# Dense gates of a PEER layer: the one-hot planes of i as products of a high and a low digit, sixteen tokens to an operation

## The chip, the cores and the metric

One core of one Trainium2 chip runs the whole program. The metric is the device time of one execution in microseconds. The five engines are called TensorE (PE in the rows, its weight loads PEld), VectorE (DVE), ScalarE (ACT), GpSimd (POOL) and SyncE (SP, which only issues DMAs here); a "q" behind a name is the engine's sequencer.

## The reference

An encoder layer over 1280 tokens (a prompt of 1024 and a sample of 256) of width 1024: a token mixer (gated linear attention and a Fourier branch), a norm, a product-key expert layer (PEER), a gate of its own, a norm. The part that matters is PEER. Each of 8 heads scores 128 + 128 half keys, takes the best 16 of either half, and of their 256 sums the best 16; each of these 16 names an expert `i*128 + j` of 16384 and has a softmax share g. So a token has 128 triples (i, j, g), and

```python
u = peer_u[idx]
a = jax.nn.gelu(jnp.einsum('td,ted->te', xb, u).astype(f32), approximate=False)
w = (g * a).astype(xb.dtype)
return jnp.einsum('te,ted->td', w, peer_v[idx])
```

## The kernel before, in words

The kernel treats the last 4 tiles of 128 tokens by fetching expert rows, and the first 6 tiles (ND = 768 tokens) densely: for these it works out the gates of all 16384 experts, most of them zero. That is the job of `dense_gates`, a stage between barriers: `best_pairs` ends before it, `experts` starts after it, and each stage ends in a barrier of all engines.

For one token the gates are a 128 x 128 matrix, G[j, i] = sum over the 128 triples of g where the triple names (i, j). The triples lie on the 128 partitions, so G is one matrix product: a one-hot plane hot_j[triple, j] as weights, and hot_g[triple, i], which is the one-hot of i times g, as the moving operand. g is split in two f16 halves g_hi and g_lo, so each token has two matmuls of 128 x 128 into one PSUM tile, 1536 in all.

VectorE makes the planes (lines 1768 to 1790). A plane is a comparison of a constant row of numbers with the token's i or j. Eight tokens (OCT) go together; in memory the token is the inner index, and for the planes of i two neighbouring key numbers (TWICE) are innermost, with i, g_hi and g_lo stored twice for it. A round of eight tokens is four operations of 1024 elements a partition: hot_i (line 1781), hot_j (1784), hot_g from g_hi (1787) and from g_lo (1788). hot_j and hot_g have a ring of 4 rounds. The operations that read hot_i wait for i_ok; the round ends with a wait of VectorE for its own last operation (hot_ok), since the next hot_i overwrites what it reads.

TensorE (lines 1792 to 1806) takes 4 tokens to a group (QUAD, 8 matmuls), waits for the round's planes (hot_ok) and, from the fifth group, until ScalarE has emptied the PSUM bank it is about to write (ev); there are four banks. Since tokens are the inner index, a token's weights lie 16 bytes apart, and its moving operand comes in pairs of two every 32 bytes. ScalarE (line 1817) copies each group, 512 elements a partition, into `out`, reordered so that the experts stage finds four i together. `out` has two halves of 32 tokens; SyncE stores each to DRAM (gate_scratch, line 1761) when full, and ScalarE waits for that store before it writes the half again.

A body is 64 tokens: 8 rounds, 16 groups, 2 stores. The first body is written out, the other eleven are a loop on each engine. Ahead of it SyncE loads the row of numbers (`row`, line 1753) and four tiles of h that only the experts stage uses; VectorE waits for the row and copies it out eight times over (lines 1770 and 1771). The order on each engine is the order written; there is no planner.

Of the kernel before, what the change touches and what calls it, by code (L numbers as in the profile page):

```python
# [32 lines left out]
P = 128  # L33
# [11 lines left out]
PH, NKEYS, TOPK, HALF = 8, 128, 16, 128  # L45
# [6 lines left out]
ND = DT * P  # L52
# [9 lines left out]
TWICE = 2  # L62
# [1653 lines left out]
def dense_gates(nc, A, R):  # L1716
# [3 lines left out]
    with ExitStack() as c:  # L1720
        sb = lambda n, s, d: c.enter_context(nc.sbuf_tensor(n, s, d))
        sem = R.semaphore
        OCT, RING, HALF_T, QUAD = 8, 4, 32, 4
        PAIRED = NKEYS // TWICE
        BODY = 2 * HALF_T
        row = sb("g_row", [P, NKEYS], f32)
        iota, iota_2 = sb("g_iota", [P, NKEYS, OCT], f16), sb("g_iota_2", [P, PAIRED, OCT, TWICE], f16)
        hot_i, hot_j = sb("g_hot_i", [P, PAIRED, OCT, TWICE], f16), sb("g_hot_j", [P, RING, NKEYS, OCT], f16)
        hot_g = sb("g_hot_g", [P, RING, 2, PAIRED, OCT, TWICE], f16)
        out = sb("g_out", [P, 2, N_GROUPS, HALF_T, I_GROUP], f32)  # L1730
        ps = c.enter_context(nc.psum_tensor("g_ps", [P, 4, QUAD, NKEYS], f32))
        iota_ok, i_ok, hot_ok, mm, ev = [sem("g_" + n) for n in "iota_ok i_ok hot_ok mm ev".split()]
# [5 lines left out]
        NQ, NO = BODY // QUAD, BODY // OCT  # L1738
# [13 lines left out]
        def _(sp):  # L1752
# [12 lines left out]

        @block.vector
        def _(dve):
            dve.wait_ge(consts, consts_all)
            for t in range(OCT):
                dve.tensor_copy(iota_2[:, :, t], row[:].rearrange("p (n c) -> p n c", c=TWICE))  # L1770
            dve.tensor_copy(iota[:], row[:].rearrange("p (n a) -> p n a", a=1).to_broadcast([P, NKEYS, OCT])
                            ).then_inc(iota_ok, 1)
            dve.wait_ge(iota_ok, 1)

            def body(n, turn, first):
                for o in range(NO):
# [12 lines left out]
                    dve.wait_ge(hot_ok, NO * n + o + 1)
            bodies(dve, body)  # L1790

        @block.tensor
        def _(pe):
            def body(n, turn, first):
                for q in range(NQ):
                    o, s = q // 2, (NO * turn + q // 2) % RING
                    if not first or q >= 4:
                        pe.wait_ge(ev, NQ * n + q - 3)
                    if q % 2 == 0:
                        pe.wait_ge(hot_ok, NO * n + o + 1)  # L1800
                    for u in range(QUAD):
                        t = QUAD * (q % 2) + u
# [572 lines left out]
```

## Time and profile before

| | us |
|---|---|
| timed runs, median of 3 | 3943.43 (3941.0 to 3948.16) |
| span of the profiled execution (first to last instruction; its own time is given by this span alone) | 3940.0 |
| PE busy in it | 3465.3 (88%) |
| DVE busy | 3008.8 (76%) |
| ACT busy | 1501.9 (38%) |
| POOL busy | 869.9 (22%) |

The shares are means over stages that are bound by different things, so they say little of one stage; the stage in question is some 270 us of the span. Positions such as 1526.04 are microseconds from the span's start. A matmul's recorded length holds its way through the array, and following matmuls overlap, so a rate of TensorE is read from starts. The granted clock (PEclk) is 1.00 at 2.4 GHz and 0.50 at 1.2 GHz. An operation's length on VectorE likewise runs some 0.08 us past the start of the one behind it.

### The profile page before, as it was taken

The numbers are of one execution on the slowest core, as the hardware profiler recorded it, in microseconds if no ns is written. First come the engines' busy times: TensorE is split into PE (matmuls) and PEld (weight loads), VectorE is DVE, ScalarE is ACT, GpSimd is POOL, SyncE is SP. The second block draws the span as 40 slices with busy tenths as digits, with TensorE's granted clock in tenths as the row PEclk, the third lists the DMA queues.
The fourth block names the chain that finished last, engine by engine and source line by source line (L and its number), as shares of the span: only waits on it lengthen the run. The fifth ranks groups of instructions, "written<-read, shape, count | busy, mean of one in ns | idle before, by whom it ended". The sixth has DMA issues, their size and how long they took to land.

```text
span 3940.0 us, 59042 instructions
## 1 busy us (share of the span) xinstructions
PE 3465.3 (88%) x19562; PEld 1930.4 (49%) x19562; DVE 3008.8 (76%) x5573; ACT 1501.9 (38%) x2654; POOL 869.9 (22%) x943
## 2 busy tenths in 40 slices
PE   7986679988899486875999999999999999999995
PEld 3545435544465244763454545454545555454543
DVE  3445335545599798995888988888888898888888
ACT  3742334433233343443333333333333333333342
POOL 1210012220011010001233333333332233333333
PEclk9986689999899796557999999999999999999998
DMA  7750268772110103667989989998989898989885
GB/s 263 281 214 14 106 240 273 271 240 100 60 42 24 68 1 100 196 195 283 346 332 356 346 344 346 350 353 342 349 343 363 341 365 334 363 339 361 342 343 192
DMA packets 284839, 996.94 MB, mean 253 GB/s; under 512 B 21008, under 2 KB 124240, under 8 KB 217552
## 3 DMA queue, kind: packets, MB, share of 16 engines
q0 software_dynamic: 110592, 671.14, 45.4%
q1 hardware_dynamic: 174160, 324.66, 22.7%
q8 instruction: 52, 0.85, 0.1%
q14 instruction: 35, 0.29, 0.0%
HBM read 860.45 MB, written 135.27 MB: 253 GB/s over the span
## 4 chain that ended last, share of the span: by engine, by line
PE 22%; DMA 13%; DVE 13%; issue 6%; ACT 1%; DVEq 0%; POOL 0%; POOLq 0%; SPq 0%; ACTq 0%
DMA x_rows<-in_peer_uv,x_index 12%; DVE acc L2055 6%; PE x_ps_a L2196 4%; PE x_ps_a L2191 4%; PE x_ps_a L2192 4%; PE x_ps_v L128 3%; PE x_ps_v L130 3%; PE x_ps_v L129 3%; DVE x_rows L2079 3%; DVE acc L2061 1%; DVE x_w L2092 1%; DVE x_w_lo L2098 1%; DMA x_gate_st<-gate_scratch 1%; ACT x_w L1998 0%; ACT x_w_hi L2004 0%
## 5 line engine op out<-in xcount | busy, mean ns | idle before, releaser
L1950 POOL DMA_INDIRECT x_rows<-in_peer_uv,x_index x512 | 577.5, 1128 | 1082.6 <-DVE acc L2055 947.3
L2055 DVE SCALAR_TENSOR_TENSOR acc<-x_rows,x_share,acc 128x1024 f32<-128x1024 f32 x512 | 655.3, 1280 | 0.0
L128 PE MATMUL x_ps_v<-x_v,x_w_hi 128*128 128x512 f16 x1536 | 588.4, 383 | 74.2 <-DVE acc L2061 74.2
L2191 PE MATMUL x_ps_a<-h_hi,x_u_hi 128*128 128x256 f16 (+1 forms) x2048 | 621.2, 327 | 23.5 <-ACT x_u_hi L1966 16.0
L2192 PE MATMUL x_ps_a<-h_lo,x_u_hi 128*128 128x256 f16 (+1 forms) x2048 | 621.0, 327 | 0.0
L130 PE MATMUL x_ps_v<-x_v,x_w_lo 128*128 128x512 f16 x1536 | 587.7, 383 | 0.0
L129 PE MATMUL x_ps_v<-x_v,x_w_hi 128*128 128x512 f16 x1536 | 587.6, 383 | 0.0
L1986 ACT ACTIVATE x_dots<-x_dots 128x1 f32<-128x1 f32 x512 | 103.6, 202 | 968.6 <-DVE x_dots L2079 968.6
L2079 DVE CUSTOM_DVE_ANT_0 x_rows<-h_lo,x_rows 128x1024 f32<-128x1024 f32 x256 | 312.4, 1220 | 86.4 <-DMA x_rows<-in_peer_uv,x_index 85.9
L2196 PE MATMUL x_ps_a<-h_hi,x_u_lo 128*128 128x256 f16 (+1 forms) x2048 | 375.5, 326 | 0.0
L2079 DVE CUSTOM_DVE_ANT_0 x_rows<-h_hi,x_rows 128x1024 f32<-128x1024 f32 x256 | 312.5, 1221 | 22.6 <-DMA x_rows<-in_peer_uv,x_index 21.7
L128 PEld LDWEIGHTS x_ps_v<-x_v,x_w_hi 128*128 128x128 f16 x1536 | 151.4, 99 | 268.0 <-DVE acc L2061 90.4
L2191 PEld LDWEIGHTS x_ps_a<-h_hi,x_u_hi 128*128 128x128 f16 x2048 | 200.9, 98 | 161.7 <-ACT x_u_hi L1966 16.2
L2192 PEld LDWEIGHTS x_ps_a<-h_lo,x_u_hi 128*128 128x128 f16 x2048 | 200.9, 98 | 136.4 <-issue 0.8
L2196 PEld LDWEIGHTS x_ps_a<-h_hi,x_u_lo 128*128 128x128 f16 x2048 | 200.8, 98 | 132.9
L1803 PE MATMUL g_ps<-g_hot_g,g_hot_j 128*128 128x128 f16 x768 | 195.0, 306 | 61.0 <-DVE g_hot_g L1788 61.0
L2092 DVE TENSOR_TENSOR x_w<-x_w,x_gate 128x512 f32<-128x512 f32 (+1 forms) x256 | 141.8, 554 | 133.0 <-ACT x_w L1998 132.0
L130 PEld LDWEIGHTS x_ps_v<-x_v,x_w_lo 128*128 128x128 f16 x1536 | 151.5, 99 | 185.0 <-issue 6.7
L129 PEld LDWEIGHTS x_ps_v<-x_v,x_w_hi 128*128 128x128 f16 x1536 | 151.5, 99 | 177.3 <-issue 6.2
L2061 DVE SCALAR_TENSOR_TENSOR acc<-x_ps_v,acc 128x1024 f32<-128x1024 f32 x192 | 233.6, 1217 | 0.0
L1948 POOL COPY x_index<-expert 128x4 uint32 (+1 forms) x128 | 64.1, 500 | 638.4 <-DVE acc L2055 361.7
L1975 ACT ACTIVATE x_gate<-x_gate_st 128x1024 f32<-128x1024 f32 x96 | 200.0, 2083 | 10.4 <-DMA x_gate_st<-gate_scratch 7.3
(332 smaller groups left out, 6585.8 us busy)
## 6 DMA issues: line engine op xcount, KB each, us to landing
x_u_st<-in_peer_u_t SPq DMA_DIRECT2D x128, 512.0 KB, 7.1
x_v<-v_scratch SPq DMA_DIRECT2D x128, 512.0 KB, 9.0
gate_scratch<-g_out SPq DMA_DIRECT2D x24, 2048.0 KB, 8.7
x_gate_st<-gate_scratch SPq DMA_DIRECT2D x96, 512.0 KB, 6.7
m_v_st<-in_peer_v POOLq DMA_DIRECT2D x72, 512.0 KB, 5.6
v_scratch<-m_v_out POOLq DMA_DIRECT2D x72, 512.0 KB, 4.4
p_v_st<-in_peer_v POOLq DMA_DIRECT2D x46, 512.0 KB, 8.7
v_scratch<-p_v_out POOLq DMA_DIRECT2D x46, 512.0 KB, 7.0
```

What stands on the lines that cost most here:

```text
L128: pe.matmul(out, lhs_hi, rhs_hi, start=first, stop=False)
L129: pe.matmul(out, lhs_hi, rhs_lo, start=False, stop=False)
L130: return pe.matmul(out, lhs_lo, rhs_hi, start=False, stop=last)
L1803: pe.matmul(ps[:, q % 4, u], hot_j[:, s, :, t], hot_g[:, s, 0, :, t], start=True, stop=False)
L1950: pool.indirect_dma_start(rows[:, m % RING], None, uv_all, bass.IndirectOffsetOnAxis(ap=index[:, tile % 2, m % PER_TILE:m % PER_TILE + 1], ...
L1975: act.activation(gate[:, :, t0:t0 + PIECE], gate_st[:].rearrange("p t e -> p e t"), ACT.Copy).then_inc(gate_ok, 1)
L2055: dve.scalar_tensor_tensor(R.acc[:, DT + tile], rows[:, r, D:2 * D], share[:, s:s + 1], R.acc[:, DT + tile], ALU.mult, ALU.add).then_inc(v ...
L2061: dve.scalar_tensor_tensor(R.acc[:, t], ps_v[:, slot], 1 / (VSCALE * GSCALE), R.acc[:, t], ALU.mult, ALU.add).then_inc(added, 1)
L2079: dve.tensor_tensor_reduce(out=rows[:, k % RING, 0:D].rearrange("p (k c) -> p k c", k=KO), in0=h_rows(R, tile), in1=rows[:, k % RING, 0:D] ...
L2191: pe.matmul(out, u_hi[:, e, ko], R.h_hi[:, ko, t], start=ko == 0, stop=False)
L2192: pe.matmul(out, u_hi[:, e, ko], R.h_lo[:, ko, t], start=False, stop=False)
L2196: last = pe.matmul(out, u_lo[:, e, ko], R.h_hi[:, ko, t], start=False, stop=ko == KO - 1)
```

## The change

Sixteen tokens (LOT) take the place of eight in one operation; the ring keeps 4 places, each twice as large. The planes of i are no longer compared with 128 numbers. i is split once, for all 768 tokens, into i_high (a multiple of 8, by adding a number so large that an f32 keeps multiples of 8 only) and i_low (0 to 7). Once per body of 64 tokens, `digits` makes 16 planes of the high digit, 8 of the low one, and multiplies the low planes by g_hi and by g_lo (`share`). hot_g of a lot is then one product for either half: high planes times shared low planes, each repeated along the other's index. hot_j is made as before, over 2048 elements. VectorE's wait for its own last product stands at the head of each looped body, no longer behind each round; its waits for TensorE, and TensorE's for a lot, come once per sixteen tokens. ScalarE's and SyncE's lines are untouched.

```diff
-        OCT, RING, HALF_T, QUAD = 8, 4, 32, 4
+        LOT, RING, HALF_T, QUAD = 16, 4, 32, 4
         PAIRED = NKEYS // TWICE
         BODY = 2 * HALF_T
+        LOW = 8
+        HIGH = NKEYS // LOW
+        BIG = 1.5 * 2.0 ** 23 * LOW
...
+        rounded = sb("g_rounded", [P, ND * TWICE], f32)
+        i_high, i_low = sb("g_i_high", [P, ND * TWICE], f16), sb("g_i_low", [P, ND * TWICE], f16)
+        is_high = sb("g_is_high", [P, HIGH, BODY * TWICE], f16)
+        is_low = sb("g_is_low", [P, LOW // TWICE, BODY * TWICE], f16)
+        share = sb("g_share", [P, 2, LOW // TWICE, BODY * TWICE], f16)
+        hot_j = sb("g_hot_j", [P, RING, NKEYS, LOT], f16)
+        hot_g = sb("g_hot_g", [P, RING, 2, PAIRED, LOT, TWICE], f16)
...
+            every_i = R.i[:].rearrange("p t c -> p (t c)")
+            dve.tensor_scalar(rounded[:], every_i, (LOW - 1) / 2, BIG, ALU.subtract, ALU.add).then_inc(rounded_ok, 1)
             dve.wait_ge(consts, consts_all)
-            for t in range(OCT):
-                dve.tensor_copy(iota_2[:, :, t], row[:].rearrange("p (n c) -> p n c", c=TWICE))
-            dve.tensor_copy(iota[:], row[:].rearrange("p (n a) -> p n a", a=1).to_broadcast([P, NKEYS, OCT])
-                            ).then_inc(iota_ok, 1)
-            dve.wait_ge(iota_ok, 1)
+            dve.tensor_copy(iota[:], row[:].rearrange("p (n a) -> p n a", a=1).to_broadcast([P, NKEYS, LOT]))
+            dve.wait_ge(rounded_ok, 1)
+            dve.tensor_scalar(i_high[:], rounded[:], BIG, None, ALU.subtract).then_inc(rounded_ok, 1)
+            dve.tensor_copy(iota_high[:], row[:, 0:NKEYS:LOW].rearrange("p (n a) -> p n a", a=1).to_broadcast(
+                [P, HIGH, BODY * TWICE]))
+            dve.wait_ge(rounded_ok, 2)
+            dve.tensor_tensor(i_low[:], every_i, i_high[:], ALU.subtract)
+            dve.tensor_copy(iota_low[:], row[:, 0:LOW].rearrange("p (n a c) -> p n a c", a=1, c=TWICE).to_broadcast(
+                [P, LOW // TWICE, BODY, TWICE])).then_inc(digits_ok, 1)
+            dve.wait_ge(digits_ok, 1)
+
+            def across(ap, n):
+                return ap.rearrange("p (a t) -> p a t", a=1).to_broadcast([P, n, BODY * TWICE])
+
+            def digits(n):
+                both = bass.ds(BODY * TWICE * n, BODY * TWICE)
+                toks = bass.ds(BODY * n, BODY)
+                dve.tensor_tensor(is_low[:], iota_low[:].rearrange("p n t c -> p n (t c)"),
+                                  across(i_low[:, both], LOW // TWICE), ALU.is_equal).then_inc(low_ok, 1)
+                dve.tensor_tensor(is_high[:], iota_high[:], across(i_high[:, both], HIGH), ALU.is_equal)
+                dve.wait_ge(low_ok, n + 1)
+                for part, g in enumerate((R.g_hi, R.g_lo)):
+                    last = dve.tensor_tensor(share[:, part], is_low[:],
+                                             across(g[:, toks].rearrange("p t c -> p (t c)"), LOW // TWICE), ALU.mult)
+                last.then_inc(share_ok, 1)
...
+                if not first:
+                    dve.wait_ge(hot_ok, NO * n)
+                digits(n)
                 for o in range(NO):
...
-                    dve.tensor_tensor(flat(hot_i[:]), flat(iota_2[:]), each(R.i[:, toks]), ALU.is_equal).then_inc(i_ok, 1)
...
                     dve.tensor_tensor(hot_j[:, s], iota[:], R.j[:, toks].rearrange("p (a t) -> p a t", a=1).to_broadcast(
-                        [P, NKEYS, OCT]), ALU.is_equal)
-                    dve.wait_ge(i_ok, NO * n + o + 1)
-                    dve.tensor_tensor(flat(hot_g[:, s, 0]), flat(hot_i[:]), each(R.g_hi[:, toks]), ALU.mult)
-                    dve.tensor_tensor(flat(hot_g[:, s, 1]), flat(hot_i[:]), each(R.g_lo[:, toks]), ALU.mult).then_inc(hot_ok, 1)
-                    dve.wait_ge(hot_ok, NO * n + o + 1)
+                        [P, NKEYS, LOT]), ALU.is_equal)
+                    if o == 0:
+                        dve.wait_ge(share_ok, n + 1)
+                    high = is_high[:, :, cols].rearrange("p (n a) t -> p n a t", a=1).to_broadcast(shape)
+                    for part in range(2):
+                        low = share[:, part, :, cols].rearrange("p (a n) t -> p a n t", a=1).to_broadcast(shape)
+                        out_g = hot_g[:, s, part].rearrange("p (n m) t c -> p n m (t c)", n=HIGH)
+                        last = dve.tensor_tensor(out_g, high, low, ALU.mult)
+                    last.then_inc(hot_ok, 1)
```

## Rows read from the trace of the kernel before

**Rows 1.** Stretches: start:end, us, busy us (instructions) of PE, PEld, DVE, ACT, POOL; PEclk, DMA share, GB/s
```profile
1524.20:1526.04 1.84, 0.00 (x0) 0.00 (x0) 1.78 (x10) 0.00 (x0) 0.00 (x0) 0.50 0.78 220
1526.04:1782.70 256.66, 204.19 (x1520) 178.84 (x1520) 239.75 (x384) 113.67 (x190) 0.00 (x0) 0.50 0.68 192
1785.60:1795.30 9.70, 0.00 (x0) 0.00 (x0) 0.00 (x0) 0.00 (x0) 0.00 (x0) 0.50 0.76 216
```
**Rows 2.** Groups of 1526:1787: xcount | busy us, mean ns | idle before <-releaser
```profile
L1817 ACT ACTIVATE g_out<-g_ps 128x512 f32<-128x512 f32 x192 | 115.1, 599 | 163.0 <-PE g_ps L1804 163.0
...
L1781 DVE TENSOR_TENSOR g_hot_i<-g_iota,i 128x1024 f16<-128x1024 f16 x96 | 66.5, 692 | 16.9 <-DVE g_hot_g L1788 16.7
L1784 DVE TENSOR_TENSOR g_hot_j<-g_iota,j 128x1024 f16<-128x1024 f16 x96 | 65.7, 684 | 0.0
...
L1788 DVE TENSOR_TENSOR g_hot_g<-g_hot_i,g_lo 128x1024 f16<-128x1024 f16 x96 | 65.7, 684 | 0.0
```
**Rows 3.** Who waited for whom, 1520:1800: us in total, times, longest
```profile
POOL x_index L1948 <- POOLq L408: 276.7, 1, 276.7
ACT g_out L1817 <- PE g_ps L1804: 163.0, 192, 22.3
...
PE g_ps L1803 <- DVE g_hot_g L1788: 61.0, 96, 10.9
DVE g_hot_i L1781 <- DVE g_hot_g L1788: 16.7, 88, 0.5
```
**Rows 4.** VectorE in order of time, stage start: start us, us, line, operation [idle before <-releaser]
```profile
1524.23 1.18 DVE L1770 CAST g_iota<-g_row 128x128 f16<-128x128 f32 x8 [6.25 <-DMA g_row<-in_iota]
1525.32 0.68 DVE L1771 CAST g_iota<-g_row 128x1024 f16<-128x1024 f32 x1
1526.04 0.69 DVE L1781 TENSOR_TENSOR g_hot_i<-g_iota,i 128x1024 f16<-128x1024 f16 x1
1526.64 0.68 DVE L1784 TENSOR_TENSOR g_hot_j<-g_iota,j 128x1024 f16<-128x1024 f16 x1
```
**Rows 5.** VectorE in order of time, round starts in the loop
```profile
1648.52 0.69 DVE L1781 TENSOR_TENSOR g_hot_i<-g_iota,i 128x1024 f16<-128x1024 f16 x1 [0.15 <-DVE g_hot_g L1788]
...
1651.17 0.69 DVE L1781 TENSOR_TENSOR g_hot_i<-g_iota,i 128x1024 f16<-128x1024 f16 x1 [0.15 <-DVE g_hot_g L1788]
...
1654.12 0.69 DVE L1781 TENSOR_TENSOR g_hot_i<-g_iota,i 128x1024 f16<-128x1024 f16 x1 [0.45 <-DVE g_hot_g L1788]
```
**Rows 6.** TensorE in order of time: first and last of a round's 16 matmuls
```profile
1651.08 0.33 PE L1803 MATMUL g_ps<-g_hot_g,g_hot_j 128*128 128x128 f16 x1 [0.49 <-DVE g_hot_g L1788]
...
1652.93 0.30 PE L1804 MATMUL g_ps<-g_hot_g,g_hot_j 128*128 128x128 f16 x1
```
**Rows 7.** VectorE in order of time, other stages: larger operations
```profile
1509.38 2.29 DVE L1584 TENSOR_TENSOR b_hits_iota<-b_place,b_hits_iota 128x4096 f16<-128x4096 f16 x1 [0.17 <-DVE b_place L1573]
1511.59 0.28 DVE L1586 TENSOR_REDUCE b_den<-b_ex 128x8 f32<-128x128 f32 x1
...
546.92 2.29 DVE L1014 SCALAR_TENSOR_TENSOR m_w_lo<-m_w_st,m_w_hi 128x2048 f16<-128x2048 f32 x1 [3.22 <-ACT m_w_hi L975]
...
1299.25 1.68 DVE L1607 TENSOR_TENSOR b_jump<-top_i 128x2400 f16<-128x2400 f16 x1
```
**Rows 8.** TensorE before the stage, in order of time (last 0.31 us long), and two stretches
```profile
1514.32 2.85 PE L1690 MATMUL b_ps<-b_hits_iota,b_unit 128*128 128x128 f16 x25 [10.84 <-DVE b_hits_iota L1589]
...
1514.30:1517.20 2.90, 2.88 (x28) 2.88 (x29) 1.70 (x4) 0.00 (x0) 0.95 (x1) 0.50 0.00 0
1517.20:1520.60 3.40, 0.45 (x7) 0.27 (x5) 0.29 (x1) 0.00 (x0) 1.40 (x1) 1.00 0.05 5
```
**Rows 9.** In order of time: VectorE's and ScalarE's last operations of the stage
```profile
1782.05 0.68 DVE L1788 TENSOR_TENSOR g_hot_g<-g_hot_i,g_lo 128x1024 f16<-128x1024 f16 x1
...
1784.98 0.60 ACT L1817 ACTIVATE g_out<-g_ps 128x512 f32<-128x512 f32 x1 [0.38 <-PE g_ps L1804]
```
**Rows 10.** DMA issues of the page: xcount, KB each, us from issue to landing
```profile
gate_scratch<-g_out SPq DMA_DIRECT2D x24, 2048.0 KB, 8.7
```

More of the change, by code:

```diff
@@ L1722, in dense_gates @@
         sem = R.semaphore
-        OCT, RING, HALF_T, QUAD = 8, 4, 32, 4
+        LOT, RING, HALF_T, QUAD = 16, 4, 32, 4
         PAIRED = NKEYS // TWICE
         BODY = 2 * HALF_T
+        LOW = 8
+        HIGH = NKEYS // LOW
+        BIG = 1.5 * 2.0 ** 23 * LOW
         row = sb("g_row", [P, NKEYS], f32)
-        iota, iota_2 = sb("g_iota", [P, NKEYS, OCT], f16), sb("g_iota_2", [P, PAIRED, OCT, TWICE], f16)
-        hot_i, hot_j = sb("g_hot_i", [P, PAIRED, OCT, TWICE], f16), sb("g_hot_j", [P, RING, NKEYS, OCT], f16)
-        hot_g = sb("g_hot_g", [P, RING, 2, PAIRED, OCT, TWICE], f16)
+        iota = sb("g_iota", [P, NKEYS, LOT], f16)
+        iota_high = sb("g_iota_high", [P, HIGH, BODY * TWICE], f16)
+        iota_low = sb("g_iota_low", [P, LOW // TWICE, BODY, TWICE], f16)
+        rounded = sb("g_rounded", [P, ND * TWICE], f32)
[5 more added lines that the diff above has]
+        hot_g = sb("g_hot_g", [P, RING, 2, PAIRED, LOT, TWICE], f16)
         out = sb("g_out", [P, 2, N_GROUPS, HALF_T, I_GROUP], f32)
         ps = c.enter_context(nc.psum_tensor("g_ps", [P, 4, QUAD, NKEYS], f32))
-        iota_ok, i_ok, hot_ok, mm, ev = [sem("g_" + n) for n in "iota_ok i_ok hot_ok mm ev".split()]
+        rounded_ok, digits_ok, low_ok, share_ok, hot_ok, mm, ev = [sem("g_" + n) for n in
+            "rounded_ok digits_ok low_ok share_ok hot_ok mm ev".split()]
         stored = [sem("g_stored0"), sem("g_stored1")]
@@ L1737, in dense_gates @@
         block = c.enter_context(nc.Block())
-        NQ, NO = BODY // QUAD, BODY // OCT
+        NQ, NO = BODY // QUAD, BODY // LOT
+        EACH = LOT // QUAD
         TURNS = 1
@@ L1775, in body @@
             def body(n, turn, first):
+                if not first:
+                    dve.wait_ge(hot_ok, NO * n)
+                digits(n)
                 for o in range(NO):
                     s = (NO * turn + o) % RING
-                    toks = bass.ds(BODY * n + OCT * o, OCT)
-                    each = lambda ap: ap.rearrange("p (a t) c -> p a (t c)", a=1).to_broadcast([P, PAIRED, OCT * TWICE])
-                    flat = lambda ap: ap.rearrange("p n t c -> p n (t c)")
-                    dve.tensor_tensor(flat(hot_i[:]), flat(iota_2[:]), each(R.i[:, toks]), ALU.is_equal).then_inc(i_ok, 1)
+                    toks = bass.ds(BODY * n + LOT * o, LOT)
+                    cols = slice(LOT * TWICE * o, LOT * TWICE * (o + 1))
+                    shape = [P, HIGH, LOW // TWICE, LOT * TWICE]
@@ L1782, in body @@
                     if not first or o >= RING:
-                        dve.wait_ge(mm, 2 * (NO * n + o - RING + 1))
+                        dve.wait_ge(mm, EACH * (NO * n + o - RING + 1))
                     dve.tensor_tensor(hot_j[:, s], iota[:], R.j[:, toks].rearrange("p (a t) -> p a t", a=1).to_broadcast(
-                        [P, NKEYS, OCT]), ALU.is_equal)
-                    dve.wait_ge(i_ok, NO * n + o + 1)
-                    dve.tensor_tensor(flat(hot_g[:, s, 0]), flat(hot_i[:]), each(R.g_hi[:, toks]), ALU.mult)
@@ L1795, in body @@
                 for q in range(NQ):
-                    o, s = q // 2, (NO * turn + q // 2) % RING
+                    o, s = q // EACH, (NO * turn + q // EACH) % RING
                     if not first or q >= 4:
                         pe.wait_ge(ev, NQ * n + q - 3)
-                    if q % 2 == 0:
+                    if q % EACH == 0:
                         pe.wait_ge(hot_ok, NO * n + o + 1)
                     for u in range(QUAD):
-                        t = QUAD * (q % 2) + u
+                        t = QUAD * (q % EACH) + u
                         pe.matmul(ps[:, q % 4, u], hot_j[:, s, :, t], hot_g[:, s, 0, :, t], start=True, stop=False)
```

## The prediction

> **What bounds the kernel now.** I read the stretches of the dense-gate stage first, then its groups by line, then who waits for whom, then single instructions in order of time. The stage runs alone: it begins at 1524.2 when VectorE leaves the wait for the iota row, VectorE works until 1782.7, TensorE and ScalarE finish at 1785.6, and the last store and the hand-over last until 1795.3 [rows 1]. GpSimd stands still for the whole of it, 276.7 us, at the barrier into the experts stage [rows 3], so whatever the stage loses or gains at its end moves the rest of the kernel with it.
>
> Inside, VectorE sets the pace. Its four lines (three stand in the rows, the fourth, L1787, is as L1788) hold 4 x 96 instructions of about 0.68 us [rows 2] and run one behind the other: their starts are 0.60 us apart [rows 4], then comes a wait for VectorE's own last result; eight tokens take 2.65 us in the loop and 2.95 us across the loop's end [rows 5]. ScalarE waited 163.0 us for TensorE, TensorE 61.0 us for VectorE, and VectorE for nothing but its own last product, 16.7 us [rows 3]. TensorE is no far second, though. It is granted half its clock (1.2 GHz) throughout [rows 1], and 16 matmuls start over 1.85 us, 0.123 us apart [rows 6]: about 1.97 us of each 2.65.
>
> **The change, VectorE.** Its two-byte operations take two elements a cycle: 0.60 us from start to start at 1024 elements [rows 4], and 2.21 us at 4096 [rows 7]. So an element costs (2.21 - 0.60)/3072 = 0.524 ns, 2048 elements take 1.137 us and 512 take 0.332 us.
>
> Removed: per 64 tokens eight rounds of four operations. By the single instructions, from the first at 1526.04 to the end of the last at 1782.05 + 0.60 [rows 4, 9], VectorE takes 256.6 us for its 96 rounds.
>
> Added: per 64 tokens once is_low (512 elements, 0.332), is_high (2048, 1.137) and two shares (512 each, 0.664) = 2.13 us; four lots of one hot_j and two products (2048 each), 12 x 1.137 = 13.64 us. Together 15.8 us. The plane comparison of i and seven of eight waits for VectorE's own products go; what stays is the one at the head of a looped body with the loop's branch, 2.95 - 4 x 0.60 = 0.55 us, eleven times. The new waits on low_ok and share_ok each have a 1.14 us operation between writer and reader (is_high, hot_j), which covers them; uncovered they would cost some 0.1 us each, 2.4 us in all. The sum is 12 x 15.8 + 11 x 0.55 = 195.6 us: 61.0 less.
>
> Setup: before, 1.81 us from the row's arrival to the first plane [rows 4]. After, behind the row: iota (2048, f32 to f16; the 1024 case took 0.68, so 1.13), i_high (1536: 0.87, at one element a cycle 1.67), iota_high (2048: 1.13), i_low (1536: 0.87), iota_low (512: 0.34) and one wait, 4.5 us: 2.7 more. `rounded` is issued ahead of the wait for the row and lies in VectorE's 6.25 us of idleness there [rows 4]; without that cover it would cost at most 1.7 us.
>
> **TensorE, ScalarE, the stores.** The matmuls, their sizes and their count stay; their operands stand twice as far apart, hot_j's columns 32 bytes instead of 16, hot_g's pairs 64 instead of 32. What that costs is not in the trace. Matmuls of this size on contiguous planes at half clock started (2.85 - 0.31)/24 = 0.106 us apart [rows 8], so the present spacing costs 0.016 us a matmul, or the engines beside it do. Bounds: nothing more, or as much again (0.138 us). I take nothing, being nearest the 0.123 of the stage's own rows, where hot_j's spacing already parts every element from the next.
>
> The Trainium skill, Advanced Engine Details and Errata, section Memory Cachelines, says that an access pays when it opens another 16-byte line: the columns of hot_j open one each already, so by this rule the wider spacing costs nothing, and the sum stays; read as a price that grows with distance, TensorE would need 0.138 us, which is rival B. Here the trace has only the one spacing to show, 0.123 us.
>
> At 0.122 us, 32 matmuls take 3.92 us against 3.41 us of VectorE for a lot, but the digits give TensorE 2.13 us to catch up: 15.7 us per 64 tokens against VectorE's 16.3. So VectorE still ends last, by 4%, and lots wait in the ring of four rather than VectorE for them. TensorE now works nearly without a gap, and a stretch of that kind (2.9 us of contiguous matmuls) was followed by a grant of the full 2.4 GHz [rows 8], while the stage's bursts of 1.97 in 2.65 us were not [rows 1]. I expect part of the stage at 2.4 GHz; it changes only the tail.
>
> Tail: before, 1785.58 - 1782.65 = 2.9 us from VectorE's end to ScalarE's end, of which 1.97 are matmuls [rows 9]. After, the last lot has 32 matmuls, 3.92 us at half clock, and TensorE is up to 1.5 us behind: 6.4 us, 3.5 more; at full clock perhaps 0.3 more. I take 2.0.
>
> Stores keep number and size: 2 MB land in 8.7 us [rows 10], a half body now comes every 8.2 us instead of 10.7. A half of `out` must be filled, stored and freed within one body of 16.3 us; ScalarE needs 8 x 0.60 = 4.8 us at least [rows 2], so a landing of up to about 11 us is hidden.
>
> Net: -61.0 + 2.7 + 2.0 = -56.3 us. The profiled execution has a span of 3940.0 us, 3.4 under the median of the timed runs, 3943.43; so 3884 in the span and 3887 timed. Other stages hold the same instructions.
>
> **The rivals.**
>
> A, the forecast: VectorE bounds the stage at about 16.3 us per 64 tokens, 3887. Its own range, from a tail of nothing and half the loop waits to 1x casts and uncovered waits, is 3880 to 3896.
>
> B, TensorE becomes the bound because wider spacing makes its reads dearer. It decides from (205.0 - 11)/1536 = 0.126 us a matmul, 205.0 (4.5 + 195.6 + 4.9) being the forecast stage from the row's arrival to ScalarE's end and 11 TensorE's wait for the first lot plus the last evacuation. At 0.138 the stage takes 11 + 1536 x 0.138 = 223 us: 3943 - (261.4 - 223) = 3905. For it: the margin is 4%. Against it: nothing in the matmuls grows, and a busier TensorE may get its full clock.
>
> C, slower: the products fall out of the two-per-cycle rate, because both operands now repeat in the middle or at the outside of a three-level pattern. At one element a cycle 2048 elements took 2.29 us [rows 7], some 2.21 from start to start, 1.07 more than I count, over 96 products 103 us: 3990. It passes the kernel of before from 53 such products on (56.3/1.07). Against it: the present operations also read repeated rows, of 8 and 16 elements, at the fast rate [rows 2]. For it: none of them repeats a level between two others. A milder form has a row: 2400 elements in rows of 15 took 1.68 us [rows 7], 0.70 ns an element all in, so 1.43 us for 2048 where I count 1.22 from start to end: 0.21 us each, 20 us for 96: 3907.
>
> D, the stores bound the stage: they used 0.68 of the DMA engines [rows 1] and will want 0.89. If a landing grows to 12.5 us, the cycle is 4.8 + 12.5 + 0.3 = 17.6 us, 1.3 us a body over A, 15 us: 3902. Against it: one store is a busy time of 0.68 x 256.6/24 = 7.3 us, still under 8.2.
>
> **How the numbers follow.** A 0.73, B 0.09, D 0.06, C in full 0.05, C in the mild form 0.05, none of these 0.02. The time is A's, 3887. The range holds A, most of B and D: 3878 to 3906. Less than 0.2% (7.9 us) can't be told from no change here. Faster holds A, B, D and mild C, 0.93; I give 0.92. Slower is C in full and a little of the rest, 0.06; the same 0.02.
>
> **What the next profile would show.** Right: 96 products and 48 hot_j of about 1.22 us each, starts 1.14 apart; is_high 12 times 1.22, the 512 forms about 0.42; the first experts load some 56 us earlier, at about 1739; TensorE still waiting for hot_g, though less than the 61.0 us. Wrong: products near 2.3 us (C) or 1.4 (C, mild); VectorE idle ahead of hot_j for the matmuls, with matmuls 0.126 us or more apart (B); ScalarE idle for gate_scratch (D); a granted clock above 0.5 with no change of VectorE's pace would bear out that the clock only touches the tail.

## The result, and the profile after

The changed kernel took 3879.1 us (median of 4 runs, 3871.14 to 3882.68) beside 3945.8 us of the kernel before (3941.0 to 3957.1): a ratio of 0.9827, 95% interval 0.9803 to 0.9852. On the 3943.43 us that the forecast started from this is 3875.2 us: 68 us less, where 56 were forecast. The median itself lies inside the range, that ratio on the forecast's own base just outside its low end. The same kernel timed twice more gave 0.9848 [0.9834, 0.9862] and 0.9858 [0.9843, 0.9873]; so the gain is some 56 to 68 us, and part of the first figure may be chance. One of its four runs of the kernel before, 3957.1 us, lies 9 us above the next; without it the median there is the 3943.43 that the forecast started from.

The page of the profiled execution (its own time 3878.46 us): span, busy time by engine, the row of the granted clock, and the stores' queue (count, KB, us from issue to landing).

```profile
span 3876.8 us, 58426 instructions
...
PE 3428.7 (88%) x19562; PEld 1919.1 (50%) x19562; DVE 2962.3 (76%) x5378; ACT 1501.6 (39%) x2654; POOL 881.2 (23%) x943
...
PEclk9986689998899698888999999999999999999998
...
gate_scratch<-g_out SPq DMA_DIRECT2D x24, 2048.0 KB, 8.8
```

The stage's groups (count | busy us, mean ns of one | idle before, and what ended it), beside [rows 2]:

```profile
L1844 PE MATMUL g_ps<-g_hot_g,g_hot_j 128*128 128x128 f16 x768 | 176.7, 292 | 28.8 <-DVE g_hot_g L1829 28.8
...
L1858 ACT ACTIVATE g_out<-g_ps 128x512 f32<-128x512 f32 x192 | 115.6, 602 | 102.0 <-PE g_ps L1845 95.3 <-DMA gate_scratch<-g_out 6.5
L1829 DVE TENSOR_TENSOR g_hot_g<-g_is_high,g_share 128x2048 f16<-128x2048 f16 x96 | 113.1, 1221 | 0.0
...
L1821 DVE TENSOR_TENSOR g_hot_j<-g_iota,j 128x2048 f16<-128x2048 f16 x48 | 58.6, 1220 | 0.0
...
L1803 DVE TENSOR_TENSOR g_is_high<-g_iota_high,g_i_high 128x2048 f16<-128x2048 f16 x12 | 14.6, 1218 | 0.0
```

Four lines of VectorE with 96 instructions of 0.68 us each have become 96 products, 48 planes of j and 12 planes of the high digit, each 1.22 us for twice the elements, and 36 small operations of 0.42. Once the row has landed VectorE waits for no other engine; the products cost what the comparisons cost, so the repeated levels keep the fast rate. The waits in the stage (total, times, longest), beside [rows 3]:

```profile
POOL x_index L1989 <- POOLq L408: 216.4, 1, 216.4
ACT g_out L1858 <- PE g_ps L1845: 95.3, 185, 27.3
...
PE g_ps L1844 <- DVE g_hot_g L1829: 28.8, 12, 16.0
...
ACT g_out L1858 <- DMA gate_scratch<-g_out: 6.5, 4, 1.9
```

GpSimd's wait for the end of the stage is 60.3 us shorter. TensorE still waits for VectorE's planes, 28.8 us, of which 16.0 at the start: VectorE is still the bound, by less.

VectorE in order of time (start, length, idle before), to be read beside [rows 4, 5]:

```profile
1519.64 1.23 DVE L1783 CAST g_iota<-g_row 128x2048 f16<-128x2048 f32 x1 [2.95 <-DMA g_row<-in_iota]
...
1524.11 0.43 DVE L1801 TENSOR_TENSOR g_is_low<-g_iota_low,g_i_low 128x512 f16<-128x512 f16 x1
...
1537.61 2.37 DVE L1829 TENSOR_TENSOR g_hot_g<-g_is_high,g_share 128x2048 f16<-128x2048 f16 x2
1540.12 0.42 DVE L1801 TENSOR_TENSOR g_is_low<-g_iota_low,g_i_low 128x512 f16<-128x512 f16 x1
...
1556.12 0.43 DVE L1801 TENSOR_TENSOR g_is_low<-g_iota_low,g_i_low 128x512 f16<-128x512 f16 x1
...
1713.63 2.36 DVE L1829 TENSOR_TENSOR g_hot_g<-g_is_high,g_share 128x2048 f16<-128x2048 f16 x2
```

The row lands at 1519.64, the first plane starts at 1524.11, bodies start 16.00 us apart (1540.12, 1556.12), and VectorE is done at 1715.99. ScalarE's last copy and the first load of the experts stage, beside [rows 9, 1]:

```profile
1720.70 0.60 ACT L1858 ACTIVATE g_out<-g_ps 128x512 f32<-128x512 f32 x1 [0.34 <-PE g_ps L1845]
```

```profile
1731.14 0.83 SPq L1929 DMA_DIRECT2D x_u_st<-in_peer_u_t  x2
```

Both profiled executions divide as follows, in us, each figure a difference of two starts or ends in the single instructions:

| | before | after | change |
|---|---|---|---|
| from the span's start to the row's arrival | 1524.23 | 1519.64 | -4.6 |
| setup: row to first plane | 1.81 | 4.47 | +2.7 |
| VectorE, first plane to its end | 256.70 | 191.88 | -64.8 |
| tail: VectorE's end to ScalarE's end | 2.84 | 5.31 | +2.5 |
| hand-over: ScalarE's end to the first experts load | 9.73 | 9.84 | +0.1 |
| from there to the span's end | 2144.73 | 2145.70 | +1.0 |
| span | 3940.0 | 3876.8 | -63.2 |

The stage itself (setup, VectorE, tail) went from 261.35 to 201.66 us: 59.7 less. The other 3.5 lie in stretches whose instructions the change doesn't touch.

### The profile page after: what moved, and what is told of

It is laid out like the page before. It is cut to its first block, busy times and chain, and to the rows that moved or that the text cites. A ratio compares the mean times of both kernels' runs of the same rounds, so it can differ in the third digit from the quotient of the medians.

```text
span 3876.8 us, 58426 instructions
## 1 busy us (share of the span) xinstructions
PE 3428.7 (88%) x19562; PEld 1919.1 (50%) x19562; DVE 2962.3 (76%) x5378; ACT 1501.6 (39%) x2654; POOL 881.2 (23%) x943
## 4 chain that ended last, share of the span: by engine, by line
PE 21%; DMA 14%; DVE 13%; issue 6%; ACT 1%; DVEq 0%; POOLq 0%; POOL 0%; SPq 0%; ACTq 0%
DMA x_rows<-in_peer_uv,x_index 13%; DVE acc L2096 6%; PE x_ps_a L2237 4%; PE x_ps_a L2233 4%; PE x_ps_a L2232 4%; PE x_ps_v L128 3%; PE x_ps_v L129 3%; PE x_ps_v L130 3%; DVE x_rows L2120 3%; DVE acc L2102 1%; DVE x_w L2133 1%; DVE x_w_lo L2139 1%; DMA x_gate_st<-gate_scratch 1%; ACT x_w L2039 1%; DVE x_stats L2189 0%
## 5 line engine op out<-in xcount | busy, mean ns | idle before, releaser
L2120 DVE CUSTOM_DVE_ANT_0 x_rows<-h_hi,x_rows 128x1024 f32<-128x1024 f32 x256 | 312.6, 1221 | 25.3 <-DMA x_rows<-in_peer_uv,x_index 24.2
L2102 DVE SCALAR_TENSOR_TENSOR acc<-x_ps_v,acc 128x1024 f32<-128x1024 f32 x192 | 234.2, 1220 | 0.0
L1844 PE MATMUL g_ps<-g_hot_g,g_hot_j 128*128 128x128 f16 x768 | 176.7, 292 | 28.8 <-DVE g_hot_g L1829 28.8
L1989 POOL COPY x_index<-expert 128x4 uint32 (+1 forms) x128 | 72.1, 563 | 572.1 <-DVE acc L2096 355.7
```

What stands on the lines that cost most here:

```text
L2102: dve.scalar_tensor_tensor(R.acc[:, t], ps_v[:, slot], 1 / (VSCALE * GSCALE), R.acc[:, t], ALU.mult, ALU.add).then_inc(added, 1)
L2120: dve.tensor_tensor_reduce(out=rows[:, k % RING, 0:D].rearrange("p (k c) -> p k c", k=KO), in0=h_rows(R, tile), in1=rows[:, k % RING, 0:D] ...
```

## The experiments

My theory after this result: VectorE bounds the stage at its instructions' own price, and the surplus over the forecast is the loop's end, priced too high, plus chance outside the stage. The rivals: the gain outside the stage is real; TensorE's full clock carries the gain; or the operation's size and not the digits brought it. The stretches of all profiled executions, in us (body: start to start; stage: row's arrival to ScalarE's end), with the granted clock from the stage's first matmul to its last and the median distance of matmul starts at 2.4 and at 1.2 GHz:

| | setup | body | tail | stage | clock | at 2.4 | at 1.2 | span |
|---|---|---|---|---|---|---|---|---|
| before | 1.81 | 21.51 | 2.84 | 261.35 | 0.50 | none | 0.122 | 3940.0 |
| after | 4.47 | 16.00 | 5.31 | 201.66 | 0.89 | 0.111 | 0.112 | 3876.8 |
| e1 again | 4.47 | 16.00 | 5.31 | 201.63 | 0.90 | 0.111 | 0.111 | 3882.6 |
| e2 sixteen alone | 3.42 | 19.43 | 4.55 | 240.20 | 0.67 | 0.111 | 0.113 | 3925.1 |
| e3 digits alone | 3.93 | 16.82 | 3.92 | 209.61 | 0.89 | 0.122 | 0.122 | 3880.5 |
| e4 wait at the foot | 4.47 | 16.30 | 5.31 | 204.73 | 0.88 | 0.111 | 0.111 | 3884.9 |
| e5 one matmul | 4.47 | 16.00 | 2.84 | 199.14 | 0.50 | none | 0.113 | 3880.5 |
| e6 one product | 4.47 | 14.65 | 12.84 | 186.34 | 0.99 | 0.112 | 0.112 | 3864.5 |
| e7 near weights | 4.47 | 16.00 | 4.75 | 201.04 | 0.87 | 0.110 | 0.110 | 3875.0 |
| e8 near moving | 4.47 | 16.00 | 2.90 | 199.19 | 0.84 | 0.062 | 0.107 | 3876.9 |
| e9 thirty-two | 5.54 | 15.59 | 9.05 | 201.49 | 0.90 | 0.110 | 0.110 | 3895.8 |
| e10 shares on GpSimd | 4.47 | 17.28 | 6.44 | 218.15 | 0.86 | 0.111 | 0.112 | 3903.1 |
| e11 mixed lots | 3.79 | 15.58 | 7.81 | 198.79 | 0.90 | 0.110 | 0.110 | 3887.6 |
| e12 again, beside e11 | 4.47 | 16.00 | 5.30 | 201.62 | 0.89 | 0.111 | 0.112 | 3882.1 |

**e1, the changed kernel again.** No edit.

> The changed kernel as it is, timed in more rounds, to see how much of its distance from the forecast is scatter. Theory 1: the stage itself gave about 60 us (58.5 to 61), and what lies beyond that is scatter of the stages that both kernels share; then the ratio comes to about 0.9845 (0.983 to 0.986), 61 us, and the moment at which the stage's first load is issued moves by several us from profile to profile. Rival: the change also gives some 8 us elsewhere; then the ratio stays at 0.9827 or below, the stage's start is alike in all profiles of this kernel, and earlier than before.

Measured: 3882.16 us (3877.18 to 3888.37, 5 runs) beside 3943.01, ratio 0.9848 [0.9834, 0.9862]. The stage is the same to 0.03 us, the span is 5.8 us longer. In three profiles of this kernel (after, e1, e12) the row arrives at 1519.64, 1520.63 and 1525.58. Over all the profiles of these runs, leaving out the chip of e9 and e10, which took 3955.7 us for the kernel before, what lies outside the stage (span less stage) goes from 3670.9 us (e3) to 3688.8 us (e11), with 3678.7 for the kernel before and 3675.1 for the one after. So differences of some us between two executions come from there, and the result's distance beyond 59.7 us is within that scatter. The medians of e1 and e12 lie 60.9 and 58.5 us below those of the kernel before, as the stage alone would have it. That no part of the rest is real can't be told from these runs: only that none is needed.

**e2, sixteen tokens to an operation, no digits.**

```diff
-        OCT, RING, HALF_T, QUAD = 8, 4, 32, 4
+        OCT, RING, HALF_T, QUAD = 16, 4, 32, 4
...
-                        dve.wait_ge(mm, 2 * (NO * n + o - RING + 1))
+                        dve.wait_ge(mm, 4 * (NO * n + o - RING + 1))
```

TensorE waits for a round's planes at every fourth group instead of every second.

> The kernel before with sixteen tokens to an operation, and nothing else: the planes of i are still compared with 128 numbers. Theory 1 (VectorE's time sets the stage): per 64 tokens 16 operations of 1.137 us and four own waits, 19.5 us instead of 21.4, 23 us less in all; the setup 1.6 us longer, the tail 1.6 longer: about 20 us faster than before, ratio 0.995. Rival (fewer, longer stretches of TensorE and its higher granted clock are what pays): most of the 63 us is there already, ratio near 0.985.

Measured: 3924.52 us beside 3943.01, ratio 0.9949 [0.9932, 0.9965], body 19.43 us: 2.08 less than before. From start to start 16 operations of 2048 elements take 18.2 us where 32 of 1024 took 19.3, and four rounds' ends take 1.2 us where eight took 2.2.

**e3, digits, eight tokens to an operation.**

```diff
-        LOT, RING, HALF_T, QUAD = 16, 4, 32, 4
+        LOT, RING, HALF_T, QUAD = 8, 4, 32, 4
```

> The changed kernel with eight tokens to an operation: digits, but short operations. Theory 1: per 64 tokens 2.13 us of digits and 24 operations of 0.60 us, 16.8 us with the loop, against 16.0: 9.5 us more than the changed kernel in the loop, 2.3 us less in setup and tail: about 7 us slower than it, 56 faster than before, ratio 0.986. Rival (long operations and long stretches of TensorE are what pays): nearer to the kernel before than to the changed one, ratio above 0.992.

Measured: 3886.05 us beside 3943.01, ratio 0.9861 [0.9845, 0.9877], body 16.82 us: 4.69 less than before. Most of the gain is the digits', in two parts: the operations take 16.6 us where they took 19.3, and the waits behind rounds, 2.2 us, shrink to one of 0.2 at the body's head, since no plane of i is overwritten within a body any more. The two don't add up (2.08 + 4.69 is more than the 5.51 of the whole), since the digits' version has no waits left behind its rounds for the larger operation to save.

**e4, the wait for VectorE's own products at the foot of a body.**

```diff
-                if not first:
-                    dve.wait_ge(hot_ok, NO * n)
                 digits(n)
...
                     last.then_inc(hot_ok, 1)
+                dve.wait_ge(hot_ok, NO * (n + 1))
```

> The changed kernel with VectorE's wait for its own last product at the foot of each body instead of the head of the next. Theory 1 (the forecast's 0.55 us for the loop's end was too dear because a wait at the head lets the branch run beside the last products): a body grows from 16.00 to about 16.3 us, VectorE's stretch by 3 to 4 us. Rival (the place does not matter, the branch is free in either): 16.0 us a body.

Measured: one run, 3886.56 us; body 16.30 us, stage 204.73, 3.1 us more than the changed kernel, all of it in VectorE's stretch (194.96 against 191.88). VectorE across a body's end in the loop:

```profile
1561.38 2.36 DVE L1827 TENSOR_TENSOR g_hot_g<-g_is_high,g_share 128x2048 f16<-128x2048 f16 x2
1564.20 0.42 DVE L1801 TENSOR_TENSOR g_is_low<-g_iota_low,g_i_low 128x512 f16<-128x512 f16 x1 [0.47 <-DVE g_hot_g L1827]
```

The products end at 1563.74, the next body starts 0.46 us later. In the changed kernel they end at 1539.98 and the next starts at 1540.12, 0.14 us later, with no idle time in its row above. What the place of the wait changes is what stands behind it. VectorE's sequencer takes the loop's branch (line 1757) at these moments, first in e4, then in the changed kernel, where the next body starts at 1556.12:

```profile
L1757 DVEq COMPARE_BRANCH  x1: 74/74/74, 1563.8 to 1563.8; - x1
```

```profile
L1757 DVEq COMPARE_BRANCH  x1: 74/74/74, 1544.9 to 1544.9; - x1
```

At the foot, the branch comes after the products' end and 0.35 us ahead of the next body; at the head, it is done 11 us ahead, while products run, and the wait and the first operation's address are left.

**e5, one matmul a token.**

```diff
-                        pe.matmul(ps[:, q % 4, u], hot_j[:, s, :, t], hot_g[:, s, 0, :, t], start=True, stop=False)
-                        last = pe.matmul(ps[:, q % 4, u], hot_j[:, s, :, t], hot_g[:, s, 1, :, t], start=False, stop=True)
+                        last = pe.matmul(ps[:, q % 4, u], hot_j[:, s, :, t], hot_g[:, s, 0, :, t], start=True, stop=True)
```

> The changed kernel without the second matmul of each token (the half g_lo is left out of the product): TensorE's work in the stage is halved, VectorE's is the same. Theory 1 (VectorE sets the stage): bodies stay at 16.0 us, and only the tail behind VectorE's last product falls, from 5.4 to about 2.8 us. Rival (TensorE sets a part of it): bodies shorter than 15.9 us.

Measured: one run, 3882.18 us. Half of TensorE's work gone, the body stays 16.00 us, to the hundredth; the tail falls from 5.31 to 2.84. The granted clock never leaves 0.50 here, and VectorE's bodies don't change. TensorE's work touches the tail alone.

**e6, one product instead of two.**

```diff
-                    for part in range(2):
+                    for part in range(1):
...
-                        last = pe.matmul(ps[:, q % 4, u], hot_j[:, s, :, t], hot_g[:, s, 1, :, t], start=False, stop=True)
+                        last = pe.matmul(ps[:, q % 4, u], hot_j[:, s, :, t], hot_g[:, s, 0, :, t], start=False, stop=True)
```

> The changed kernel without the product of the half g_lo (TensorE multiplies the g_hi planes twice in its place): VectorE has 11.2 us a body, TensorE as before 128 matmuls at 0.1125 us, 14.4 us. Theory: TensorE takes over as the bound close behind, so bodies come to about 14.4 us and the stage loses only some 19 us (12 x 1.6), ratio to the kernel before about 0.979; VectorE then waits for matmuls ahead of hot_j. Rival (TensorE speeds up when it is pressed, as the higher granted clock would have it): bodies near 11.5 us, some 50 us less, ratio about 0.971.

Measured: 3865.53 us beside 3944.84, ratio 0.9795 [0.9778, 0.9811]; body 14.65 us, where VectorE alone would need 16.00 - 4 x 1.137 = 11.45. The first two bodies do take 11.45 us, until the ring is full. Two waits of its stage:

```profile
ACT g_out L1858 <- PE g_ps L1845: 86.2, 99, 26.1
...
DVE g_hot_j L1821 <- PE g_ps L1845: 29.1, 29, 1.4
```

The second row is new: VectorE waits for the matmuls that free the ring. TensorE's 128 matmuls of a body take 128 x 0.112 = 14.3 us at least. So beyond 1.4 to 1.7 us a body VectorE's savings buy nothing, unless TensorE's reads get cheaper too.

**e7 and e8, operands that are read from neighbouring elements.** In e7 a matmul reads its 128 weights side by side, in e8 its 128 moving elements. The edits stand here for one of each token's two matmuls; the other has the same.

```diff
-hot_j[:, s, :, t]
+hot_j[:, s].rearrange("p n t -> p (n t)")[:, t * P:(t + 1) * P]
```

```diff
-hot_g[:, s, 0, :, t]
+hot_g[:, s, 0].rearrange("p n t c -> p (n t c)")[:, t * P:(t + 1) * P]
```

> The changed kernel with TensorE reading its weights from 128 adjacent elements of the same planes instead of elements 32 bytes apart (so the product is not the gates). In the changed kernel matmuls start 0.110 to 0.120 us apart at either granted clock. Theory: the distance between weights sets that, so adjacent weights bring it to about 0.06 us where 2.4 GHz is granted and 0.107 where 1.2 GHz is. Rival: the distance between the pairs of the moving operand sets it, and it stays at 0.11. Stage: the same 16.0 us a body in either case, VectorE-bound, with a tail shorter by up to 1.6 us.

> The changed kernel with TensorE reading its moving operand from 128 adjacent elements instead of pairs 64 bytes apart (so the product is not the gates); weights as in the changed kernel. Theory (the weights' distance sets the pace): matmuls still 0.11 us apart at either granted clock. Rival (the moving operand's does): about 0.06 us at 2.4 GHz. Bodies 16.0 us in either case.

Measured: one run each, 3876.57 and 3878.47 us. The weights were the wrong suspect: side by side they take 114 ns (median) to load instead of 144, and matmuls start 0.110 us apart instead of 0.111. The moving operand sets the pace: side by side it gives 0.062 us at 2.4 GHz and 0.107 at 1.2. Four matmuls of e8, at a granted clock of 1.00:

```profile
1555.20 0.23 PE L1844 MATMUL g_ps<-g_hot_g,g_hot_j 128*128 128x128 f16 x1
1555.27 0.22 PE L1845 MATMUL g_ps<-g_hot_g,g_hot_j 128*128 128x128 f16 x1
1555.33 0.23 PE L1844 MATMUL g_ps<-g_hot_g,g_hot_j 128*128 128x128 f16 x1
1555.39 0.23 PE L1845 MATMUL g_ps<-g_hot_g,g_hot_j 128*128 128x128 f16 x1
```

The same in the changed kernel, pairs 64 bytes apart, with the stretches that they lie in (busy us of PE, PEld, DVE, ACT, POOL; then PEclk, DMA share, GB/s):

```profile
1534.54 0.29 PE L1845 MATMUL g_ps<-g_hot_g,g_hot_j 128*128 128x128 f16 x1
1534.65 0.29 PE L1844 MATMUL g_ps<-g_hot_g,g_hot_j 128*128 128x128 f16 x1
...
1547.90 0.29 PE L1844 MATMUL g_ps<-g_hot_g,g_hot_j 128*128 128x128 f16 x1
1548.01 0.29 PE L1845 MATMUL g_ps<-g_hot_g,g_hot_j 128*128 128x128 f16 x1
```

```profile
1533.90:1547.40 13.50, 12.30 (x108) 12.04 (x107) 13.36 (x15) 7.87 (x14) 0.00 (x0) 1.00 0.62 174
1547.60:1550.80 3.20, 3.20 (x31) 3.20 (x29) 3.20 (x4) 2.09 (x5) 0.00 (x0) 0.50 1.03 289
```

0.11 us at a granted clock of 1.00, 0.11 at 0.50: with spaced pairs twice the clock buys nothing. Since adjacent elements bring 0.062 us at 1.00 (e8), the reading of the moving operand is the limit.

**e9, thirty-two tokens to an operation.**

```diff
-        LOT, RING, HALF_T, QUAD = 16, 4, 32, 4
+        LOT, RING, HALF_T, QUAD = 32, 2, 32, 4
```

> The changed kernel with 32 tokens to an operation and a ring of two instead of four (the same memory). Theory 1: per 64 tokens six operations of 4096 elements at 2.21 us and the digits of 2.13, 15.4 us a body with the wait at its head 15.6, against 16.0: 4 to 5 us less in the loop; the setup 1.1 us longer, the tail up to 3.6 us longer (64 matmuls behind the last product): within 1 us of the changed kernel. Rival (a ring of two lots holds VectorE up until TensorE is through): bodies above 16.0 us, slower by 5 us or more.

Measured: 3885.64 us beside 3955.73, ratio 0.9829 [0.9815, 0.9844]. Each of the twelve bodies gains 0.41 us, 4.98 us in VectorE's stretch; setup loses 1.07 and the tail 3.74, since the last lot has 64 matmuls. The stage is 0.2 us shorter: no gain.

**e10, the shares on GpSimd**, with the j planes of two lots made meanwhile.

```diff
+        @block.gpsimd
+        def _(pool):
+            def body(n, turn, first):
+                toks = bass.ds(BODY * n, BODY)
+                pool.wait_ge(low_ok, 2 * n + 1)
+                for part, g in enumerate((R.g_hi, R.g_lo)):
+                    last = pool.tensor_tensor(share[:, part], is_low[:], ..., ALU.mult)
+                last.then_inc(share_ok, 1)
+            bodies(pool, body)
...
+                    for ahead in ((0, 1), (), (2,), (3,))[o]:
```

> The changed kernel with the two products of low planes and gates (512 elements each, once per body) moved from VectorE to GpSimd, which stands idle in this stage; two planes of j are made ahead of the first product to cover it. Theory: VectorE loses 0.66 us a body, 8 us in all, ratio to the kernel before lower than the changed kernel's by 0.002, and TensorE's 14.4 us a body are still hidden. Rival: GpSimd's reads and VectorE's get into each other's way, or GpSimd needs more than the 3.4 us that cover it, so bodies stay at 16.0 us or grow.

Measured: 3913.84 us beside 3955.73, ratio 0.9901 [0.9886, 0.9916]; body 17.28 us, 1.28 more. VectorE and GpSimd at one body's start:

```profile
1615.06 1.22 DVE L1814 TENSOR_TENSOR g_is_high<-g_iota_high,g_i_high 128x2048 f16<-128x2048 f16 x1
1616.19 4.31 DVE L1828 TENSOR_TENSOR g_hot_j<-g_iota,j 128x2048 f16<-128x2048 f16 x2
```

```profile
1615.33 1.99 POOL L1784 TENSOR_TENSOR g_share<-g_is_low,g_hi 128x512 f16<-128x512 f16 x1 [13.19 <-DVE g_is_low L1812]
1617.27 2.15 POOL L1784 TENSOR_TENSOR g_share<-g_is_low,g_lo 128x512 f16<-128x512 f16 x1
```

What takes VectorE 0.34 us each takes GpSimd 1.99 and 2.15, and while it runs VectorE's two planes take 4.31 us instead of 2.36: 1.95 us lost for 0.66 saved, which is the 1.28. The Trainium skill, SBUF — State Buffer, section Who interferes with whom, says that a VectorE instruction with both inputs in SBUF contends with a GpSimd instruction that reads SBUF. The rows of the two planes agree: 3.2 us of them fall together with GpSimd's work, and VectorE lost 1.95 of these, not all. VectorE's `is_high`, which began 0.27 us ahead of GpSimd, kept its 1.22 us.

**e11, lots of 32 but for the last body, which has 16, and the digits of i split ahead of the wait for the row; e12, the changed kernel beside it.**

```diff
-        LOT, RING, HALF_T, QUAD = 16, 4, 32, 4
+        LOT, RING, HALF_T, QUAD = 32, 2, 32, 4
...
+            return 4 if isinstance(n, int) and n == LAST else 2
...
-            dve.tensor_tensor(i_low[:], every_i, i_high[:], ALU.subtract)
+            dve.tensor_tensor(i_low[:], every_i, i_high[:], ALU.subtract).then_inc(digits_ok, 1)
+            dve.wait_ge(consts, consts_all)
```

> Built from the runs so far: 32 tokens to an operation in the first eleven bodies (15.59 us a body was measured so, at the price of a longer tail), sixteen in the last, so that the tail stays that of the changed kernel (5.3 us); and i_high and i_low are made before the row of numbers arrives, since they don't need it. Theory: from the row's arrival to ScalarE's last copy 3.8 + 187.3 + 5.3 = 196.4 us against 201.6, so 5 us less in the stage, and a ratio lower than the changed kernel's by 0.0013, which its scatter may hide. Rival: the ring of two holds VectorE up again where the lots change, or the wider first lots start TensorE later than the tail can give back: no less than 200 us in the stage.

> The changed kernel beside the one with mixed lots, on the same chip. Theory: the stage takes 201.6 us again, to 0.2 us, while the stretches before and behind it, which hold the same instructions in every run, move by several us; ratio 0.983 to 0.986.

Measured: e11 3878.16 us, ratio 0.9835 [0.9821, 0.9848]; e12 3886.29 us, 0.9858 [0.9843, 0.9873], both beside 3944.77. The stage is 2.8 us shorter: 0.7 in the setup, 4.7 in VectorE's stretch, and 2.5 lost in the tail. The tail should have stayed, its last lots being the same. ScalarE waits for the stores far more than the 6.5 us of the changed kernel:

```profile
ACT g_out L1873 <- DMA gate_scratch<-g_out: 24.4, 20, 1.8
```

But these waits don't make the tail, as the stretches of TensorE's last body show, first e11, then the changed kernel (busy us of PE, PEld, DVE, ACT, POOL; then PEclk, DMA share, GB/s):

```profile
1707.49:1722.00 14.51, 14.51 (x129) 14.51 (x128) 7.64 (x7) 9.01 (x16) 0.00 (x0) 1.00 1.00 283
```

```profile
1705.83:1720.40 14.57, 14.57 (x128) 14.57 (x128) 10.16 (x9) 9.04 (x15) 0.00 (x0) 0.88 0.92 259
```

In either TensorE works without a gap, for the same 14.5 us; in e11 it never waits for ScalarE there. It begins 7.64 us before VectorE's end in e11 (1715.13) and 10.16 before it in the changed kernel (1715.99), and that is the 2.5 us: until then it is, in e11, still busy with the lot of 32 before, in the changed kernel it waits 1.17 us for its first lot. So wider lots that reach TensorE later take back what narrow last lots should have saved, which was the expectation's rival in its mechanism, though the stage came out under 200 us. The two intervals just overlap, and the stage accounts for 2.8 of the 8.1 us between the medians. So e11 has the shortest stage of the kernels that do the whole work, and in the median it is below both kernels that stand beside it; that its time beats the change's is not settled.

## Why the prediction was right and where it was wrong

**The bound and the prices: right.** VectorE bound the stage before and does after. 1.137 and 0.332 us from start to start were taken from other shapes [rows 4, 7], and a body's work came out as 15.77 us. The setup, three casts and the two operations of the split, took 4.47 us where 4.5 were forecast, and `rounded` lay in idle time: VectorE still idled 2.95 us before the row landed. The new waits cost nothing. Rival C, which alone would have made the kernel slower, fell: 1221 ns for a product, 1220 for a comparison.

**The loop's end: the term that was mis-sized.** The sum had 11 x 0.55 us, from a round of before at whose foot the wait stands [rows 5]. The change puts it at the head, and 16.00 - 15.77 = 0.23 us is left: 3.5 us less. e4 puts it back and pays 3.1 us. The prediction saw the wait move ("the one at the head of a looped body") and priced it as if it had not. The rows that it read part the two prices: a round's end without the branch is 2.65 - 4 x 0.60 = 0.25 us, with it 0.55 [rows 5], and only the first is left at the head. Half of the loop waits, to which A's own range went down, is still 0.28 us. With setup and tail this makes 201.66 us for the stage where 205.0 were forecast, so the mechanism's own gain is 59.7 us and not 56.3.

**The range: its low end was the failure.** From 3887 to 3875.2 are 12 us; the loop's end with setup and tail is 3.4 of them, and the rest is a term that the prediction put at nothing. The own range of A reached down to 3880 and the whole one to 3878 by bounds of the tail and the loop alone. The prediction took "Other stages hold the same instructions" to mean that they take the same time; the profiles have them some 18 us apart (3670.9 to 3688.8, without e9 and e10), and the three timings of one kernel go from 0.9827 to 0.9858. With the loop's end right, the forecast would have been 3884, and half of that scatter to either side takes a range from there down to 3875, at whose very edge the measured 3875.2 stands. What makes those stages differ from one execution to the next stays open, and so does whether all of the rest is such scatter.

**TensorE: the order of the limits right, the reasons wrong.** The stage has 0.111 us a matmul in the median and 14.2 to 14.6 us a body, where 0.122 and 15.7 were assumed; VectorE leads by 1.4 to 1.8 us a body, some 10%, not by 4%. Rival B had the direction reversed: with pairs 64 bytes apart matmuls start closer together than with pairs 32 apart. The weights stand 32 bytes apart instead of 16 there, and no run parts these two; e7 shows only that weights side by side leave the pace as it is. e3 has the old distance at the new clock, and its pace is the old one:

```profile
1563.19 0.30 PE L1844 MATMUL g_ps<-g_hot_g,g_hot_j 128*128 128x128 f16 x1
1563.32 0.30 PE L1845 MATMUL g_ps<-g_hot_g,g_hot_j 128*128 128x128 f16 x1
1563.44 0.31 PE L1844 MATMUL g_ps<-g_hot_g,g_hot_j 128*128 128x128 f16 x1
1563.56 0.31 PE L1845 MATMUL g_ps<-g_hot_g,g_hot_j 128*128 128x128 f16 x1
```

The tail took 2.5 us more where 2.0 were guessed between 3.5 at half clock and 0.3 at full clock. The full clock came for most of the stage, as forecast, and the tail did not shrink with it: the middle value was near by luck. The tail's stretch in the changed kernel lies at a granted clock of 1.00:

```profile
1715.99:1721.30 5.31, 4.68 (x41) 4.42 (x39) 0.00 (x1) 3.61 (x6) 0.00 (x0) 1.00 1.02 290
```

It holds the last lot's 32 x 0.111 = 3.6 us of matmuls, the lateness of TensorE and the last copy.

The Trainium skill, Advanced Engine Details and Errata, section Memory Cachelines, was drawn on for "the wider spacing costs nothing": an access pays when it opens another 16-byte line. For the weights e7 shows the price in their load (144 ns against 114 side by side) and none in the matmuls' pace. For the moving operand the direction agrees: spaced pairs open a line with every second element, and cost 0.111 us against 0.062 side by side at 2.4 GHz (e8). The section wants at least two hits on a line to absorb the latency; a pair has two, and they did not absorb it here. By the rule pairs 32 and 64 bytes apart cost the same; the runs have 0.122 and 0.111 (with the weights' distance changed as well), and there the measurement decides.

**The stores: right.** A landing takes 8.8 us (8.7 before), they use 0.86 of the DMA engines in VectorE's stretch where 0.89 were forecast, and ScalarE waits 6.5 us for them in all. At 15.6 us a body ScalarE waits 24.4 us (e11), yet TensorE does not wait for ScalarE there: rival D binds in none of these runs, and the next limit that one shows is TensorE's (e6).

**The signals.** The first experts load came at 1731.14, not at about 1739: 4.6 us because the row arrived that much earlier (1519.64, not 1524.23), 3.4 by a stage shorter than forecast. A granted clock above 0.5 without a change of VectorE's pace came as named; e5 and e8 show it from both sides, with 16.00 us a body at 0.50 and at 0.84.

## What to carry to other kernels

When planes of a one-hot of n values are what an engine is busy with, splitting the value into two digits trades the comparison of every plane for a few small planes and a product that costs what the comparison cost, and the weight is multiplied into the small planes (0.66 us a body here). The planes last for a body, so the waits behind each round go too. Put a wait for an engine's own results at the head of a looped body rather than at its foot: the branch then runs under the last operations. And give a range room for the scatter of stages that the change doesn't touch: repeated timings of the same kernel tell it, one profile doesn't.

## What the runs showed of the hardware

- A matmul of 128 x 128 in f16 whose moving operand comes in pairs spaced apart doesn't gain from the granted clock: 0.122 us with pairs 32 bytes apart at either level (before, e3), 0.110 to 0.113 with 64 (after, e1, e2) and with 128 (e9, e11), the weights' distance being half of the pairs' in each; side by side 0.107 at 1.2 GHz and 0.062 at 2.4 (e8).
- Weights side by side load in 114 ns against 144 with 32 bytes between them, and the matmuls' pace stays (e7).
- Products whose inputs repeat, the one in the middle and the other at the outside of a three-level pattern, run at the pace of the comparisons: 1.14 us from start to start for 2048 elements (after), 2.20 for 4096 (e9).
- A loop's branch on VectorE that stands behind the engine's wait for its own result makes the body 0.30 us longer (e4, 16.30 us) than one that is taken while products run (after, 16.00).
